# Feed-forward down-projections: seven block products of sums in place of eight, for seven of eight sets of inner blocks

## The edit

The 32 inner blocks of a feed-forward go in eight sets of four. In a set, the four up-projections come first, and then the down-projection of these four blocks: tokens, inner columns and output columns are halved, which makes a 2x2 block product of eight block products (256 tokens x 256 inner columns x 512 output columns, 12 matmuls of 128x512 each). In the first seven sets, Winograd's form of Strassen's scheme makes it from seven products. Its sums of left blocks (`Y`: VectorE one, GpSimd three for each half of the inner columns) and of right blocks (`T3`, `T4`, and two in place in `R`: GpSimd) are made before the split into high and low parts. `A_hi`, `A_lo` hold the split left blocks. Products that share a term go on in the same banks (`ONTO`); VectorE adds each bank to `ffo` after its product (`gather`). The last set goes by token tile with all eight products, both output halves of a tile at once. There are eleven weight splits for a set (four up, seven down) where eight were; the down weights are loaded into `R` and not into the ring. The next layer's first input products go tile by tile. The diff is cut to the parts that carry this:

```diff
+        A_hi = sb("A_hi", [P, 2, 7, 256], F32R, c=mh)
+        A_lo = sb("A_lo", [P, 2, 7, 256], F32R, c=mh)
+        Y = sb("Y", [P, 2, 4, 256], c=mh)
...
+        H_hi = sb("H_hi", [P, 4, T], F32R, c=mh)
+        R = sb("R", [P, 6, D], c=mh)
...
+        H_lo = sb("H_lo", [P, 4, T], F32R, c=mh)
...
+        X = sb("X", [P, 2, 4, 256], c=mh)
...
+            def mlp_weights(first, at, out_first):
+                for it in range(SETS):
+                    ups, downs = at + 32 * (it // 4) + 4 * (it % 4), at + 32 * (it // 4) + 16 + 2 * (it % 4)
+                    for s in range(4):
+                        sp.wait_ge(sem("w_lo"), (unit(first, it - 1, s) if it else first - RING + s) + 1)
+                        sp.dma_start(ring[:, s, :], wstream[ups + UP_ORDER[s]]).then_inc(slot_sems[s], 16)
+                    if it:
+                        sp.wait_ge(sem("w_lo"), unit(first, it - 1, 9) + 1)
+                    else:
+                        sp.wait_ge(sem("w_used"), RING + out_first + KD)
+                    for r in range(4):
+                        if it and r == 3:
+                            sp.wait_ge(sem("w_lo"), unit(first, it - 1, 10) + 1)
+                        sp.dma_start(R[:, r, :], wstream[downs + 8 * (r % 2) + r // 2]).then_inc(sem(f"in{r}"), 16)
...
+        B11, B12, B21, B22, T3, T4 = range(6)
+        UNIT_OF = (B11, T3, B11, B21, B12, T4, B22)
+        SUM_OF = {1: 1, 4: 2, 2: 3, 5: 4}
+        LAST_UNITS = (B11, B12, B21, B22)
+        A_GROUPS = ((X, slice(0, 1), slice(0, 1)), (Y, slice(0, 1), slice(1, 2)), (X, slice(2, 4), slice(2, 4)),
+                    (Y, slice(1, 3), slice(4, 6)), (Y, slice(3, 4), slice(6, 7)))
+        A_OF = (0, 1, 5, 2, 4, 3, 6)
+        A_READY = (6, 7, 9, 8, 9, 8, 10)
+        P_BANK = (0, 4, 0, 2, 0, 4, 0)
+        ONTO = (2, 4, 5, 6)
+        SUM_BEFORE = {2: 1, 4: 3, 5: 2, 6: 5}
+        C_OF = ((0, 0), (2, 1), (2, 0), (0, 0), (2, 1), (2, 0), (0, 1))
+        C_NEW = (0, 1, 2, 6)
+        NEXT_TURN = (0, 2, 2, None)
...
+        def up_bank(it, s):
+            return bank[(6, 7, 2, 3)[s] if it else s][:, :]
+
+        def h_of(s):
+
+            return X[:, s // 2, 2 * (s % 2):2 * (s % 2) + 2, :].rearrange("p a t -> p (a t)")
+
+        def unit_slot(first, it, s):
+            if it == SETS - 1 and s == 7:
+                return DD[2][:, 0, :], DD[3][:, 0, :]
+            w = unit(first, it, s) % RING
+            return DM[2][:, w, :], DM[3][:, w, :]
+
+        def unit_source(it, s):
+            if s < 4:
+                return ring[:, s, :]
+            return R[:, LAST_UNITS[s - 4] if it == SETS - 1 else UNIT_OF[s - 4], :]
...
+            def product(it, n):
+                wh_, wl_ = unit_slot(first, it, 4 + n)
+                weights(pe, unit(first, it, 4 + n))
+                pe.wait_ge(sem("a_lo"), 74 * c + 10 * it + A_READY[n])
+                if n in SUM_BEFORE:
+                    pe.wait_ge(sem("c_sum"), 49 * c + 7 * it + SUM_BEFORE[n])
+                elif n == 0 and it:
+                    pe.wait_ge(sem("c_sum"), 49 * c + 7 * it)
+                for p in range(2):
+                    w = half(p)
+                    for j in range(2):
+                        t = slice(j * P, (j + 1) * P)
+                        ins = mm3(pe, bank[P_BANK[n] + j][:, :], A_hi[:, p, A_OF[n], t], A_lo[:, p, A_OF[n], t], wh_[:, w], wl_[:, w],
+                                  p == 0 and n not in ONTO, p == 1, onto=True)
+                ins.then_inc(sem("w_used"), 1)
...
+            for it in range(SETS):
+                if it:
                     for s in range(4):
-                        weights(pe, first + s)
-                        up(s, 0, 0, 3 * P)
-                        if s == 2:
-                            turn_tile(pe, 2 * c, 3)
-                    pe.wait_ge(sem("u_low"), 8 * c + 4)
-                    for s in range(4):
-                        up(s, 0, 3 * P, T).then_inc(sem("w_used"), 1)
-                for s in range(4 * (1 - it), HF):
-                    weights(pe, first + s, it, MB)
-                    if s < 4:
-                        pe.wait_ge(sem("right_out"), 4 * c + s + 1)
-                    else:
-                        pe.wait_ge(sem("relu_done"), it * HF + (2 * HF * c + s - 3))
-                    up(s, it, 0, T).then_inc(sem("w_used"), 1)
-                if it:
-                    pe.wait_ge(sem("left_out"), 8 * c + 4)
-                for j in range(J):
-                    ch = first + HF + j
-                    weights(pe, ch, it, MB)
-                    pe.wait_ge(sem("h_lo"), it * HF + (2 * HF * c + 2 * j + 2))
-                    for f in (2 * j, 2 * j + 1):
-                        for i in range(NT):
-                            ins = down(i, f, 4 + i, ch)
-                    ins.then_inc(sem("w_used"), 1)
-                for j in range(J):
-                    ch = first + HF + J + j
-                    weights(pe, ch, it, MB)
-                    for f in (2 * j, 2 * j + 1):
-                        for i in range(NT if it == 0 else 2):
-                            ins = down(i, f, i, ch, d_weights(j) if it else None)
-                            if it == 1 and f == HF - 1:
-                                ins.then_inc(sem("tile_done"), 1)
-                    if it == 0:
-                        ins.then_inc(sem("w_used"), 1)
-            for f in range(HF):
-                ins = down(2, f, 2, first + HF + J + f // 2, d_weights(f // 2))
-            ins.then_inc(sem("tile_done"), 1)
+                        weights(pe, unit(first, it, s))
+                        up(it, s, 0, T).then_inc(sem("w_used"), 1)
+                if it < SETS - 1:
+                    for n in range(7):
+                        product(it, n)
...
+            def down(i, n, p):
+                wh_, wl_ = unit_slot(first, last, 4 + n)
+                s, t, w = 2 * p + n // 2, slice(i * P, (i + 1) * P), half(p)
+                return mm3(pe, bank[2 * i + n % 2][:, :], H_hi[:, s, t], H_lo[:, s, t], wh_[:, w], wl_[:, w], n < 2 and p == 0, n >= 2 and p == 1)
+            pe.wait_ge(sem("c_sum"), 49 * c + 7 * last)
+            for i in range(NT - 1):
+                for n, p in ((0, 0), (0, 1), (1, 0), (1, 1), (2, 0), (3, 0), (2, 1), (3, 1)):
+                    if i == 0:
+                        weights(pe, unit(first, last, 4 + n))
+                        pe.wait_ge(sem("a_lo"), 74 * c + 70 + 2 * p + n // 2 + 1)
+                    ins = down(i, n, p)
+                ins.then_inc(sem("tile_done"), 1)
             if c == 0:
                 turn_tile(pe, 1, 0)
-                turn_tile(pe, 1, 1)
-            for f in range(HF):
-                if c == 0 and f == HF - 4:
-                    turn_tile(pe, 1, 2)
-                ins = down(3, f, 3, first + HF + J + f // 2, d_weights(f // 2))
-                if f % 2:
-                    ins.then_inc(sem("w_used"), 1)
-
-        def d_ready(eng, first, c, i):
+            for n in range(4):
+                for p in range(2):
+                    ins = down(3, n, p)
+                    if n < 3 or p == 1:
+                        ins.then_inc(sem("w_used"), 1)
...
+            for it in range(SETS - 1):
+                for p in range(2):
+                    relu(it, 2 * p)
+                    if p == 0:
+                        unit_hi(it, 4)
+                    left_hi(it, 0, p)
+                    left_hi(it, 1, p)
+                    if p:
+                        unit_hi(it, 6)
+                    relu(it, 2 * p + 1)
+                    unit_hi(it, 7 if p else 5)
+                    left_hi(it, 2, p)
+                    left_hi(it, 3, p)
+                    left_hi(it, 4, p)
+                for s in range(8, PER_SET):
+                    unit_hi(it, s)
+                for s in range(4):
+                    unit_hi(it + 1, s)
...
+            def left_lo(it, g, p):
+                src, at, to = A_GROUPS[g]
+                e.wait_ge(sem("a_hi"), 74 * c + 10 * it + 5 * p + g + 1)
+                e.tensor_tensor(A_lo[:, p, to, :], src[:, p, at, :], A_hi[:, p, to, :].bitcast(F32), ALU.subtract).then_inc(sem("a_lo"), 1)
+
+            def gather(it, k):
+                used(e, unit(first, it, 4 + k))
+                if it or k:
+                    e.wait_ge(sem("c_sum"), 49 * c + 7 * it + k)
+                t0, hf = C_OF[k]
+                for j in range(2):
+                    o, b = ffo[:, t0 + j, half(hf)], bank[P_BANK[k] + j][:, :]
+                    ins = e.tensor_copy(o, b) if it == 0 and k in C_NEW else e.tensor_tensor(o, b, o, ALU.add)
+                ins.then_inc(sem("c_sum"), 1)
+
+            for it in range(SETS - 1):
+                squared(it, 0)
+                s3(it, 0)
+                unit_lo(it, 4)
+                left_lo(it, 0, 0)
+                left_lo(it, 1, 0)
+                squared(it, 1)
+                unit_lo(it, 5)
+                left_lo(it, 2, 0)
+                left_lo(it, 3, 0)
```

(204 more changed lines are left out.)

211 lines of the change are left out of this document (72 added, 139 removed).

## The program it belongs to

```python
D_MODEL, SEQ, D_FF, DEPTH = 1024, 512, 4096, 2
...
def rmsnorm(x, w):
    x32 = x.astype(jnp.float32)
    y = x32 * lax.rsqrt(jnp.mean(x32 * x32, axis=-1, keepdims=True) + NORM_EPS)
    return (y * w.astype(jnp.float32)).astype(x.dtype)
...
# in every layer, after the mixer (f is the feed-forward):
#   u = rmsnorm(x, norm_ffn_pre); h = relu(u @ w_ffn_up) ** 2
#   x = x + rmsnorm(h @ w_ffn_down, norm_ffn_post)
```

## Where the time went without the edit

| what | value |
|---|---|
| time, median of 3 runs | 1516.96 us (1515.44 to 1517.04) |
| span of the profiled execution, first to last instruction | 1514.8 us |
| TensorE matmul (PE) busy | 1443.0 us, 95% |
| TensorE weight load (PEld, overlaps PE) busy | 1215.5 us, 80% |
| VectorE (DVE) busy | 821.9 us, 54% |
| ScalarE (ACT) busy | 673.7 us, 44% |
| GpSimd (POOL) busy | 114.8 us, 8% |
| chain that ended last | PE 86%, DVE 8%, ACT 3%, issue 1% |
| granted TensorE clock, mean | 0.984 |

### One profiled run, no edit

The page is one execution under the profiler, slowest core; times in us unless marked ns, Lnnn a source line. Parts: engine busy times, 40 slices in busy tenths (PEclk is TensorE's granted clock), DMA queues, the critical chain, the costliest instruction groups (busy, mean ns, idle before and its releaser), DMA issues.

```text
span 1514.8 us, 24703 instructions
## 1 busy us (share of the span) xinstructions
PE 1443.0 (95%) x9753; PEld 1215.5 (80%) x9753; DVE 821.9 (54%) x1464; ACT 673.7 (44%) x1156; POOL 114.8 (8%) x166
## 2 busy tenths in 40 slices
PE   5999989999899999999999997999799999999997
PEld 4777767788789888878888986988779888888886
DVE  4378656777765542244347636676555552344443
ACT  5554525444554441134335435787644441134331
POOL 0100112323100000000000002111100000000000
PEclk8999999999999999999999998999999999999999
DMA  6222200001042332323331231000032332323321
GB/s 232 84 84 97 71 14 2 2 2 57 19 178 88 112 117 75 112 84 97 112 125 56 87 137 56 2 2 3 11 130 71 109 96 102 112 70 97 112 84 56
DMA packets 32607, 119.37 MB, mean 79 GB/s; under 512 B 3696, under 2 KB 3824, under 8 KB 32496
## 3 DMA queue, kind: packets, MB, share of 16 engines
q1 hardware_dynamic: 29808, 108.84, 22.0%
q10 hardware_dynamic: 2688, 8.98, 1.7%
HBM read 115.71 MB, written 2.10 MB: 78 GB/s over the span
## 4 chain that ended last, share of the span: by engine, by line
PE 86%; DVE 8%; ACT 3%; issue 1%; DMA 0%; ACTq 0%; DVEq 0%; POOL 0%; POOLq 0%
PE bank L339 22%; PE bank L341 22%; PE bank L340 22%; PE bank L2579 2%; PE bank L2594 2%; PE bank L1160 2%; PE bank L2563 1%; PE bank L2569 1%; PE bank L1142 1%; PE bank L2162 1%; PE bank L1106 1%; PE bank L1046 1%; PE bank L1150 1%; DVE ul_m L461 1%; DVE Ti L1529 1%
## 5 line engine op out<-in xcount | busy, mean ns | idle before, releaser
L332 DVE TENSOR_TENSOR wl_m<-ring,wh_m 128x1024 fp32r<-128x1024 f32 x124 | 152.0, 1226 | 157.8 <-ACT wh_m L324 156.0
L339 PE MATMUL bank<-uh_m,wh_m 128*128 128x512 f32 (+2 forms) x576 | 213.9, 371 | 4.0 <-DVE ul_m L461 2.1
L324 ACT ACTIVATE wh_m<-ring 128x1024 fp32r<-128x1024 f32 x124 | 131.6, 1061 | 192.1 <-PE bank L341 189.7
L341 PE MATMUL bank<-uh_m,wl_m 128*128 128x512 f32 (+2 forms) x576 | 213.3, 370 | 0.0
L340 PE MATMUL bank<-ul_m,wh_m 128*128 128x512 f32 (+2 forms) x576 | 213.3, 370 | 0.0
L339 PE MATMUL bank<-wh_m,hh 128*128 128x512 f32 x448 | 174.4, 389 | 0.0
L340 PE MATMUL bank<-wl_m,hh 128*128 128x512 f32 x448 | 174.3, 389 | 0.0
L341 PE MATMUL bank<-wh_m,hl 128*128 128x512 f32 x448 | 174.3, 389 | 0.0
L1960 DVE TENSOR_TENSOR hraw<-hraw 128x512 f32<-128x512 f32 x64 | 44.3, 692 | 159.3 <-ACT hraw L1916 159.1
L1916 ACT ACTIVATE hraw<-bank 128x512 f32<-128x512 f32 x64 | 38.4, 600 | 207.1 <-PE bank L341 207.1
L339 PEld LDWEIGHTS bank<-uh_m,wh_m 128*128 128x128 f32 x576 | 108.4, 188 | 22.9 <-DVE ul_m L461 3.0
(11 more groups left out here) (422 smaller groups left out, 2743.0 us busy)
## 6 DMA issues: line engine op xcount, KB each, us to landing
ring<-in_wstream_dram SPq DMA_DIRECT2D x200, 512.0 KB, 3.5
rowbuf<-in_rows_dram ACTq DMA_DIRECT2D x6, 512.0 KB, 3.8
xres<-in_x_dram SPq DMA_DIRECT2D x4, 512.0 KB, 6.8
xres<-in_x_dram ACTq DMA_DIRECT2D x1, 2048.0 KB, 10.0
out_dram<-xres ACTq DMA_DIRECT2D x4, 512.0 KB, 4.0
prerow<-in_rows_dram ACTq DMA_DIRECT2D x3, 512.0 KB, 5.1
con<-in_consts_dram SPq DMA_DIRECT2D x1, 873.5 KB, 13.5
par<-in_params_dram SPq DMA_DIRECT2D x1, 680.5 KB, 11.8
```

Of the source, the lines that this page charges most:

```text
L324: a.sig(a.e.activation(dn[2][:, c % RING, :], slot(c), ACT.Copy), sem("w_hi"), it * per + c + 1)
L332: v.sig(v.e.tensor_tensor(dn[3][:, c % RING, :], slot(c), dn[2][:, c % RING, :].bitcast(F32), ALU.subtract), sem("w_lo"), it * per + c + 1)
L339: pe.matmul(out, lh, rh, start=start, stop=False)
L341: return pe.matmul(out, ll, rh, start=False, stop=stop)
```

## On the chip

The kernel now needs 0.86% more time.

The changed kernel takes 1530.95 us (median of four runs, 1529.26 to 1531.79) against 1516.74 us before: a ratio of 1.0086, 95% interval [1.0073, 1.0099]. It is slower by 14 us, where 62 us less had been forecast.

What follows compares the result with a forecast made beforehand. The prediction took TensorE to bound the feed-forwards: 168 matmuls fewer at 0.389 us save 65.4 us, less 2 to 5 us for starts, hand-over and tail, with other waits covered. It forecast 1455 us, range 1448 to 1470.

Steps and rivals of the forecast that it cites:

- TensorE is the limit before the change: In the feed-forwards, TensorE was taken as busy for all 50 of 50 us, so fewer matmuls shorten the end directly.
- What a matmul costs, 0.389 us,: Down-projection: a 128x512 matmul was priced at 389 ns, so 168 fewer over both layers save 65.4 us.
- a set takes 70 us and leaves the other engines room: Per set: TensorE 70 us for 180 matmuls, against VectorE some 32, ScalarE some 19 and GpSimd some 13 us.
- the chain to the third product is covered: In a set, the third product comes 9.3 us later, against about 7 us for relu, square, two GpSimd sums and split.
- the first two products need only the first three up-projections: In a set, products one and two were said not to need the fourth up-projection; the waits look covered.
- The strongest way to a slower kernel that the prediction named: GpSimd's chain, slowed by VectorE, late 6 us in each of 14 sets: 84 us, near 1536 us; slower by over 0.2%: 0.04.
- 2 to 5 us for the starts, the hand-over and the tail: Allowance of 2 to 5 us for a layer's start, the tile-to-tile hand-over at its end and a slightly longer tail.

## Afterwards

### Why the prediction was wrong

The main cause: the 168 matmuls that the change saves are worth 37 us and not 65, and the work that makes them superfluous costs 51 us, nearly all of it waits on TensorE and stretches at a lower granted clock (0.50 to 0.59) behind the long ones, where 2 to 5 us had been allowed. With 168 such matmuls left out of the kernel before and nothing else touched, it took 1479.8 us against 1516.7; the changed kernel took 1530.95, where 1455 had been forecast (1448 to 1470). Of the miss of 76 us, the price of a matmul makes some 28 and the waits 48; the waits alone make the kernel slower than before. Of the 51 us, GpSimd's sums account for 28 (1503.0 us without them) and the chain at the hand-over to the next layer for 16 (1515.0 us with that chain shortened). No run had both edits. In the traces the two do not touch: without the sums, TensorE still waits 10.9 us at the hand-over; with the shorter chain, it still waits 24.2 us in the sets, where the changed kernel has 24.6.

- **That TensorE is the limit before the change** was right: 36.9 us came off when its matmuls did.
- **What a matmul costs, 0.389 us,** is the step that failed first. That is the duration in the row; the next one starts 0.227 us later, and 168 left out were worth 0.220 us each. The prediction had the number at hand: the window that it cited has 222 matmuls in 50 us, 0.225 us for one.
- **That a set takes 70 us and leaves the other engines room** fell with it. All of TensorE's times were too long by 0.389 / 0.227: a set takes 41.8 us, and VectorE is busy for 38.7 us of it. VectorE's work had been put at 32 us (its terms add up to 31); with GpSimd's sums left out it was 29.8 us for a set, so the rest is what GpSimd beside it adds. GpSimd's work, put at 13 us, took 17.6.
- **That the chain to the third product is covered** by the two products before it failed by about a microsecond, by the same factor. The chain from the fourth up-projection through relu, square, two GpSimd sums and the splits was put at about 7 us, and took 6.4 in layer 0's second set (543.6 to 550.0 us); but the two products that were to cover it take 5.4 us and not 9.3. With the three left sums on GpSimd left out, the waits of the twelve later sets vanished, and the kernel took 1510.7 us, 20.2 less; 12 us of this lie in these twelve sets.
- **That the first two products need only the first three up-projections** left out the order of VectorE's instructions, and with it the first set of each layer. The split for the first product stands there behind those of the sums that GpSimd makes of the first two blocks. In layer 0's first set these sums ended at 495.6 us, their splits, beside the next weight sum, at 498.7, and only then came the square and the split for the first product, which started at 500.3: 7 us of wait, and then products whose starts lie 0.43 us apart for 5 us, at a granted clock of 0.52, right behind the wait of 6.95 us. With the three left sums left out, the wait was still 5.1 us, with two of VectorE's instructions stretched to 2.6 and 2.9 us beside the weight sums; with all of GpSimd's sums left out, it was 0.75 us, the granted clock behind it was 1.00 and the kernel took 1503.0 us, 7.7 less than with the left sums alone left out. The later sets have the same order and wait 0.5 us there at most. The likely reason is that a layer's first four up-projections are done for three token tiles and then for the fourth, so that its four blocks come 2.7 us apart and not 5.4; no run altered that.
- **The strongest way to a slower kernel that the prediction named** was the chain through GpSimd, slowed by VectorE beside it and late by 6 us in every set. The chain was the right place, though VectorE too was held up by GpSimd, by 8.9 us a set. The wait was 7 us in the first set of a layer and 1.0 to 2.5 us in the later ones; the kernel ended slower all the same, because the gain was so much smaller and the hand-over came on top.
- **2 to 5 us for the starts, the hand-over and the tail** was the other mis-sized term: the hand-over alone cost 17 us by the trace. A token tile's chain there (bank sums, norm, residual, second norm, turn, splits) goes through VectorE once in 8 to 13 us: the sums of the four tiles began at 801.7, 811.5, 819.9 and 832.6 us. TensorE needs 5.4 us for a tile now that the last set has only four inner blocks; before, a tile had 48 matmuls, 10.9 us, and its left half was summed, squared and scaled ahead. With that chain shortened (no post-norm and no residual addition there), the kernel took 1515.0 us, 15.9 less, and the 10.9 us of waits were 1.1. Putting the same work in another order only moved the wait: 3.5 us less, with runs that overlap. With TensorE's tiles made as long as before by 16.3 us of added products, the stretch from the last set into the next layer grew by only 5.2 us, and the waits fell to 3.7.

What is left of the 51 us after 28 and 16 is about 7 us, which no run isolated. By the traces, it is 1.2 us at the end, a quarter of a microsecond for each later set (19.29 us for 84 products without GpSimd's sums, against 84 x 0.227 = 19.04) and some 2 us in each first set.

### What to carry to other kernels

Price an instruction that comes in streams by the distance between starts (length of a busy window by the instructions in it), never by the duration in its row: the factor here was 1.7 (0.389 against 0.227 us for a 128x512 matmul), and it also shrinks the cover under which all added work has to fit. When an algorithm with fewer products is paid for with sums on other engines, draw the chain from the last input to the first product that needs it, in those shorter times, and look apart at the first and the last turn of the loop, where the cover is thinnest (here 7.0 us of wait in a layer's first set, 1.0 to 2.5 us in a later one). A pass that finishes its tiles faster than the engines behind can take them over gains little there (here 5.4 us of products for a tile whose chain goes through VectorE once in 8 to 13 us).

### What the runs showed of the hardware

A VectorE operation with both inputs in SBUF was held up while a GpSimd operation ran that had started 0.1 us before it (2.61 us in place of 0.42), and the other way round (1.70 us in place of 0.73). Timelines from 488 us of the changed kernel, VectorE and then GpSimd:

```profile
488.27 0.42 DVE L2062 TENSOR_TENSOR A_lo<-X,A_hi 128x256 fp32r<-128x256 f32 x1
488.61 2.61 DVE L2062 TENSOR_TENSOR A_lo<-Y,A_hi 128x256 fp32r<-128x256 f32 x1
...
491.85 1.22 DVE L2050 TENSOR_TENSOR wl_m<-R,wh_m 128x1024 fp32r<-128x1024 f32 x1
...
488.50 2.44 POOL L2164 TENSOR_TENSOR R<-R 128x1024 f32<-128x1024 f32 x1 [12.03 <-DVE wl_m L2050]
491.96 1.70 POOL L2171 TENSOR_TENSOR Y<-X 128x256 f32<-128x256 f32 x1 [1.03 <-DVE X L2054]
```

The same form takes 0.42 us ahead of the sum and 2.61 us when it starts 0.1 us after it; it ends 0.3 us after the sum does. At 491.96 it is GpSimd that starts 0.1 us later: VectorE's split takes its usual 1.22 us, and GpSimd's sum 1.70 us, where the same shape took 0.73 at 494.87. Without GpSimd's sums the mean of the small splits was 422 ns, with them 1514. VectorE's addition of a PSUM bank to `ffo`, which has one input in SBUF, kept its time beside them: two at 564.00 us took 1.29 us together, while GpSimd's weight sums ran from 562.87 to 569.30; the mean over the whole kernel is 684 ns with the sums and 686 without.
